# Expert stage: 160 fixed places per expert and overflow blocks, in place of every expert over its whole group

## What was changed

Each token is now put into XB twice, once for each of its two experts. An expert has 160 fixed places; assignments beyond those go to 31 overflow blocks of 128 places, given out by count of the expert. The expert stage runs 63 units: 32 experts on 160 rows each (128 + 32), and 31 overflow blocks on 128 rows each, placed between the experts. The weights of an overflow block are fetched by indirect DMAs whose row numbers come from the routing; for a block without an expert these numbers lie beyond the bounds, and nothing is to be fetched, nor is its result stored. The matmuls of all 31 blocks are run all the same. PE's down product of the last 32 rows puts four column quarters into four partition groups. The product is no longer weighted in stage d: stage e gathers two rows per token and multiplies each by its weight (w1, w2). Three sets of weight buffers replace two, and the first three are loaded in stage c. The rows of XB and the overflow rows of YB are set to zero during stage b. Routing is done once, for 16 tiles together, with ranks by a matmul with a triangular matrix; the attention half of the output projection takes 4 matmuls over 128 partitions in place of 8 over 64.

```diff
-CAPG = 640
-NSLOT = 4 * CAPG
-OOB = 4096.0
-NCH = CAPG // 128
+CAP = 160
+REM = CAP - 128
+NJ = 128 // REM
+NOV = 31
+SOV = NEXP * CAP
+NSLOT = SOV + NOV * 128
+NWB = 3
+BIGI = 20000.0
...
+def expert_units():
+
+    units = [("e", 0)]
+    for e in range(1, NEXP):
+        units.append(("e", e))
+        units.append(("o", e - 1))
+    return units
...
+        def sp_store_fixed(sp, e):
+
+            u = XU_POS["e", e]
+            b = e % 2
+            sp.wait_ge(d_yA, dn_act(DN0[u + 1]))
+            sp.wait_ge(d_yV, dn_dve(DN0[u + 1]))
+            r0 = e * CAP
+            sp.dma_start(out=YB[r0:r0 + 128, :], in_=ysm[b]).then_inc(ym_st[b], 16)
+            w = D // NJ
+            for j in range(NJ):
+                sp.dma_start(out=YB[r0 + 128:r0 + CAP, j * w:(j + 1) * w], in_=ysr[b][j * REM:(j + 1) * REM, 0:w]).then_inc(ym_st[b], 16)
+
+        def sp_load_rows(sp, u):
+            kind, k = XU[u]
+            b = u % 3
+            if u >= 3:
+                sp.wait_ge(d_tp, u - 2)
+            if kind == "e":
+                sp.dma_start(out=xs[b][:, 0, :], in_=XB[k * CAP:k * CAP + 128, :]).then_inc(d_xs[b], 16)
+                sp.dma_start(out=xs[b][0:REM, 1, :], in_=XB[k * CAP + 128:(k + 1) * CAP, :]).then_inc(d_xs[b], 16)
+            else:
+                r0 = SOV + k * 128
+                sp.dma_start(out=xs[b][:, 0, :], in_=XB[r0:r0 + 128, :]).then_inc(d_xs[b], 16)
...
+            pe.matmul(pf[5][:, :], lhsT=ltb, rhs=AB.rearrange("p t e -> p (t e)"), start=True, stop=False)
+            ins = None
+            for t in range(NTO - 1):
+                n = NTO - 1 - t
+                ins = pe.matmul(pf[5][:, (t + 1) * 32:512].rearrange("p (t e) -> p t e", e=32), lhsT=onesb,
+                                rhs=AB[:, t:t + 1, :].broadcast_to([128, n, 32]), start=False, stop=(t == NTO - 2))
+            ins.then_inc(c_rk, 1)
...
+        def pe_d_transposes(pe, u):
+            kind, k = XU[u]
+            b = u % 3
+            nstat = sum(2 if XU[q][0] == "e" else 1 for q in range(b, u + 1, 3))
+            pe.wait_ge(d_xs[b], 16 * nstat)
+            if u > 0:
+                pe.wait_ge(d_xTA, u)
+            ins = None
+            for c in range(8):
+                ins = pe.transpose(out=pb[0][:, c * 128:(c + 1) * 128], in_=xs[b][:, 0, c * 128:(c + 1) * 128], identity=identb)
+            if kind == "e":
+                if k > 0:
+                    pe.wait_ge(d_xTV, k)
                 for c in range(8):
-                    ins = pe.transpose(out=pb[n % 2][:, c * 128:(c + 1) * 128], in_=xs[:, ch, c * 128:(c + 1) * 128], identity=identb)
-                ins.then_inc(d_tp, 1)
-
-        def pe_d_gu(pe, ex, k):
-            b = ex % 2
-            n0, n1, fc = gu_steps[k]
-            s = ex * 8 + k
-            if k == 0:
-                pe.wait_ge(d_w[0][b], 16 * (ex // 2 + 1))
-                pe.wait_ge(d_w[1][b], 16 * (ex // 2 + 1))
-                if ex % 8 == 0:
-                    pe.wait_ge(d_xTA, 2 * (ex // 8 + 1))
-                    pe.wait_ge(d_xTV, 3 * (ex // 8 + 1))
+                    ins = pe.transpose(out=pb[1][:, c * REM:(c + 1) * REM], in_=xs[b][0:REM, 1, c * 128:(c + 1) * 128], identity=identb[0:REM, 0:REM])
+            ins.then_inc(d_tp, 1)
+
+        def pe_d_gu(pe, u, half):
+
+            kind, k = XU[u]
+            s = 2 * u + half
+            if kind == "e":
+                wg, wu, n = wgb[k % NWB], wub[k % NWB], CAP
+            else:
+                wg, wu, n = ogb[k % 2], oub[k % 2], 128
+            if half == 0:
+                if kind == "e":
+                    pe.wait_ge(d_w[k % NWB], 48 * (k // NWB + 1))
+                    pe.wait_ge(d_xTV, k + 1)
+                else:
+                    pe.wait_ge(d_ow[k % 2], 128 * (k // 2 + 1))
+                pe.wait_ge(d_xTA, u + 1)
             if s >= 2:
                 pe.wait_ge(d_hid, s - 1)
-            pg, pu = pf[2 * (s % 2)], pf[2 * (s % 2) + 1]
-            mm_chain(pe, pg[:, 0:n1 - n0], [(wgb[b][:, c, fc * 128:(fc + 1) * 128], xTg[:, c, n0:n1]) for c in range(8)])
-            mm_chain(pe, pu[:, 0:n1 - n0], [(wub[b][:, c, fc * 128:(fc + 1) * 128], xTg[:, c, n0:n1]) for c in range(8)]).then_inc(d_gu, 1)
-
-        def pe_d_dn(pe, ex, k):
-            b = ex % 2
-            ch, cg = k // 2, k % 2
-            s = ex * 10 + k
-            if k == 0:
-                pe.wait_ge(d_w[2][b], 16 * (ex // 2 + 1))
-                pe.wait_ge(d_hid, 8 * (ex + 1))
+            ins = None
+            for j in range(2):
+                fc = 2 * half + j
+                bank = pf[2 * (s % 2) + j]
+                mm_chain(pe, bank[:, 0:n], [(wg[:, c, fc * 128:(fc + 1) * 128], xT[u % 2][:, c, 0:n]) for c in range(8)])
+                ins = mm_chain(pe, bank[:, 256:256 + n], [(wu[:, c, fc * 128:(fc + 1) * 128], xT[u % 2][:, c, 0:n]) for c in range(8)])
+            ins.then_inc(d_gu, 1)
+
+        def pe_dn_free(pe, s):
             if s >= 2:
-                pe.wait_ge(d_y, s - 1)
-            mm_chain(pe, pf[4 + s % 2][:, :], [(hid[b][:, fc, ch * 128:(ch + 1) * 128], wdb[b][:, fc, cg * 512:(cg + 1) * 512]) for fc in range(4)]).then_inc(d_dn, 1)
+                if s % 2 == 0:
+                    pe.wait_ge(d_yA, s // 2)
+                else:
+                    pe.wait_ge(d_yV, s // 2)
+
+        def pe_d_dn(pe, u):
+            kind, k = XU[u]
+            wd = wdb[k % NWB] if kind == "e" else odb[k % 2]
+            pe.wait_ge(d_hid, 2 * (u + 1))
+            for cg in range(2):
+                s = DN0[u] + cg
+                pe_dn_free(pe, s)
+                mm_chain(pe, pf[4 + s % 2][:, :], [(hid[u % 2][:, fc, 0:128], wd[:, fc, cg * 512:(cg + 1) * 512]) for fc in range(4)]).then_inc(d_dn, 1)
+
+        def pe_d_dn_rem(pe, u):
+
+            kind, k = XU[u]
+            if kind != "e":
+                return
+            s = DN0[u] + 2
+            w = D // NJ
+            pe_dn_free(pe, s)
+            ins = None
+            for fc in range(4):
+                for j in range(NJ):
+                    ins = pe.matmul(pf[4 + s % 2][j * REM:(j + 1) * REM, 0:w], lhsT=hid[u % 2][:, fc, 128:CAP],
+                                    rhs=wdb[k % NWB][:, fc, j * w:(j + 1) * w], start=(fc == 0), stop=(fc == 3))
+            ins.then_inc(d_dn, 1)
...
         def pe_stage_d(pe):
-            for g in range(4):
-                pe_d_transposes(pe, g)
-                for k in range(8):
-                    pe_d_gu(pe, 8 * g, k)
-                for el in range(8):
-                    ex = 8 * g + el
-                    for k in range(10):
-                        if el < 7 and k < 8:
-                            pe_d_gu(pe, ex + 1, k)
-                        pe_d_dn(pe, ex, k)
+            pe_d_transposes(pe, 0)
+            for u in range(len(XU) + 1):
+                if u < len(XU):
+                    pe_d_gu(pe, u, 0)
+                if u > 0:
+                    pe_d_dn(pe, u - 1)
+                if u < len(XU):
+                    pe_d_gu(pe, u, 1)
+                if u + 1 < len(XU):
+                    pe_d_transposes(pe, u + 1)
+                if u > 0:
+                    pe_d_dn_rem(pe, u - 1)
...
+        def dve_d_hid(dve, u, half):
+            s = 2 * u + half
+            n = CAP if XU[u][0] == "e" else 128
+            dve.wait_ge(d_sg, s + 1)
+            if half == 0 and u >= 2:
+                dve.wait_ge(d_dn, DN0[u - 1])
+            gu = pfa[:, (s % 2) * 1024:(s % 2) * 1024 + 1024].rearrange("p (j c) -> p j c", j=2)
+            dve.tensor_tensor(out=hid[u % 2][:, 2 * half:2 * half + 2, 0:n], in0=sgb[s % 2][:, :, 0:n], in1=gu[:, :, 256:256 + n],
+                              op=ALU.mult).then_inc(d_hid, 1)
...
+        def pool_load_weights(pool, e):
+            b = e % NWB
+            if e >= NWB:
+                pool.wait_ge(d_dn, DN0[XU_POS["e", e - NWB] + 1])
+            pool.dma_start(out=wgb[b].rearrange("p (a c) n -> p a (c n)", a=2), in_=ewg[e].rearrange("(p a c) n -> p a (c n)", a=2, c=4)).then_inc(d_w[b], 16)
+            pool.dma_start(out=wub[b].rearrange("p (a c) n -> p a (c n)", a=2), in_=ewu[e].rearrange("(p a c) n -> p a (c n)", a=2, c=4)).then_inc(d_w[b], 16)
+            pool.dma_start(out=wdb[b], in_=ewd[e].rearrange("(c p) n -> p c n", p=128)).then_inc(d_w[b], 16)
+
+        def pool_load_overflow(pool, k, bgu, bdn):
+
+            b = k % 2
+            if k >= 2:
+                pool.wait_ge(d_dn, DN0[XU_POS["o", k - 2] + 1])
+            gv = ewg.rearrange("e (p a c) n -> (e p a) (c n)", a=2, c=4)
+            uv = ewu.rearrange("e (p a c) n -> (e p a) (c n)", a=2, c=4)
+            dv = ewd.rearrange("e f n -> (e f) n")
+            for j in range(2):
+                pool.indirect_dma_start(out=ogb[b][:, 4 * j:4 * j + 4, :].rearrange("p c n -> p (c n)"), out_offset=None, in_=gv,
+                                        in_offset=bass.IndirectOffsetOnAxis(ap=wix[:, k, j:j + 1], axis=0),
```

(113 more changed lines are left out.)

543 lines of the change are left out of this document (306 added, 237 removed).

## What the kernel has to compute

```python
h = h + mixed @ w_out[l]
u = _rmsnorm(h, norm2_w[l])
# _hier_moe(u)
g_logits = hf @ wg + bg;  g_sel = argmax(g_logits);  g_w = softmax(g_logits)[rows, g_sel]
e_sel_logits = (einsum('td,gde->tge', hf, we) + be)[rows, g_sel]
top_v, top_i = lax.top_k(e_sel_logits, 2)
weights = g_w[:, None] * softmax(top_v)
expert = g_sel[:, None] * 8 + top_i
# per chosen expert: (silu(x @ w_gate[e]) * (x @ w_up[e])) @ w_down[e], weighted, summed
h = h + moe
return _rmsnorm(h, final_norm_w)
```

## The kernel as it stood

| | |
|---|---|
| time, median of 3 runs | 3058.31 us (3048.29 to 3091.28) |
| the profiled execution | 3045.4 us, its span 3043.6 us |
| span of the 8 cores | 3017.2 to 3043.6 us |
| PE busy | 2095.7 us (69%) |
| DVE busy | 1119.7 us (37%) |
| ACT busy | 834.7 us (27%) |
| POOL busy | 627.8 us (21%) |
| weight loads (ewg, ewu, ewd) | 96 of 1024.0 KB written |
| idle of the first transposes of a group (L946) | 128.8 us |

### Its profile

One profiled execution on the slowest core, in us unless ns is written; L12 is line 12 of the kernel. 1 busy time (PEld: TensorE's weight loads), 2 busy tenths in 40 slices (PEclk: granted clock), 3 DMA queues, 4 the chain that ended last, 5 costly groups with the idle time before them and its releaser, 6 DMA issues.

```text
span 3043.6 us, 40194 instructions; the slowest of 8 cores (3017.2 to 3043.6 us)
## 1 busy us (share of the span) xinstructions
PE 2095.7 (69%) x12308; PEld 1115.8 (37%) x12308; DVE 1119.7 (37%) x2334; ACT 834.7 (27%) x1699; POOL 627.8 (21%) x803
## 2 busy tenths in 40 slices
PE   1788788775337776665476764699599599869910
PEld 0344444442124444420133333355255255435500
DVE  0224444423434454469022224144244334424433
ACT  1344444453645555420011110111011011011112
POOL 0224434321114443333000003100000000100022
PEclk9779898886555555555555555799799799979965
DMA  9212111110141112310611211877678847747645
GB/s 188 56 42 60 49 48 60 44 46 16 57 117 29 48 51 74 77 42 20 153 52 56 65 42 53 139 119 117 121 111 123 151 70 125 123 96 125 98 170 195
DMA packets 194314, 261.00 MB, mean 86 GB/s; under 512 B 27803, under 2 KB 151835, under 8 KB 194108
## 3 DMA queue, kind: packets, MB, share of 16 engines
q0 software_dynamic: 90048, 121.91, 24.1%
q1 hardware_dynamic: 104060, 136.53, 15.4%
HBM read 307.62 MB, written 60.01 MB: 121 GB/s over the span
## 4 chain that ended last, share of the span: by engine, by line
PE 52%; DVE 11%; issue 10%; DMA 10%; ACT 7%; SPq 5%; POOL 5%; DVEq 1%; ACTq 0%; POOLq 0%
PE pf L474 41%; DMA arena<-WB 3%; DVE arena L1479 2%; DMA arena<-H 2%; POOL arena L1740 2%; DMA arena<-VS 2%; PE pb L849 2%; PE pf L828 2%; PE pf L672 1%; ACT arena L1182 1%; PE pf L810 1%; POOL arena L1671 1%; POOL arena L1715 1%; PE pf L908 1%; SPq L496 1%
## 5 line engine op out<-in xcount | busy, mean ns | idle before, releaser
L474 PE MATMUL pf<-arena 128*128 128x512 bf16 (+5 forms) x7552 | 1433.4, 351 | 150.5 <-ACT arena L1017 66.5
L474 PEld LDWEIGHTS pf<-arena 128*128 128x128 bf16 (+2 forms) x7552 | 679.0, 110 | 869.8 <-issue 406.4
L1233 ACT ACTIVATE arena<-pf 128x512 f32<-128x512 f32 (+1 forms) x256 | 111.9, 437 | 690.8 <-PE pf L474 689.6
L1593 DVE TENSOR_TENSOR arena<-arena,pf 128x512 bf16<-128x512 f32 (+1 forms) x256 | 124.5, 488 | 469.5 <-ACT arena L1233 372.3
L1182 ACT ACTIVATE arena<-pf,arena 128x384 bf16<-128x384 f32 x384 | 201.5, 577 | 132.8 <-PE pf L810 132.8
L1740 POOL TENSOR_TENSOR arena<-arena 128x384 bf16<-128x384 bf16 x192 | 174.7, 910 | 298.7 <-ACT arena L1182 298.5
L828 PE MATMUL pf<-arena 128*65 128x128 bf16 x1152 | 179.9, 307 | 70.2 <-POOL arena L1740 52.5
L1612 DVE SCALAR_TENSOR_TENSOR arena<-pf,arena 128x512 f32<-128x512 f32 x280 | 209.6, 749 | 37.4 <-PE pf L474 32.2
L828 PEld LDWEIGHTS pf<-arena 128*65 128x65 bf16 x1152 | 113.1, 157 | 135.6 <-issue 132.5
L1778 POOL DMA_DIRECT2D arena<-ewd x32 | 24.3, 758 | 668.2 <-PE pf L474 668.2
L810 PE MATMUL pf<-arena 64*128 64x128 bf16 x1152 | 97.3, 301 | 32.9 <-DVE arena L1454 32.9
(11 more groups left out here) (187 smaller groups left out, 2090.2 us busy)
## 6 DMA issues: line engine op xcount, KB each, us to landing
arena<-ewg POOLq DMA_DIRECT2D x32, 1024.0 KB, 15.3
arena<-ewu POOLq DMA_DIRECT2D x32, 1024.0 KB, 19.6
arena<-ewd POOLq DMA_DIRECT2D x32, 1024.0 KB, 9.9
arena<-xw SPq DMA_DIRECT2D x48, 512.0 KB, 4.2
arena<-VS SPq DMA_DIRECT2D x92, 130.0 KB, 3.3
arena<-KS SPq DMA_DIRECT2D x92, 128.0 KB, 3.1
YB<-arena SPq DMA_DIRECT2D x4, 2560.0 KB, 18.1
H<-arena SPq DMA_DIRECT2D x16, 512.0 KB, 2.9
```

The costliest lines, as they stand in the source:

```text
L474: ins = pe.matmul(out, lhsT=l, rhs=r, start=(j == 0), stop=(j == n - 1))
L1233: act.activation(out=sgb[s % 2][:, 0:n1 - n0], in_=pf[2 * (s % 2)][:, 0:n1 - n0], func=AF.Silu).then_inc(d_sg, 1)
L1593: dve.tensor_tensor(out=hid[ex % 2][:, fc, n0:n1], in0=sgb[s % 2][:, 0:n1 - n0], in1=pf[2 * (s % 2) + 1][:, 0:n1 - n0], op=ALU.mult).then_ ...
```

## Timing with the edit

Faster: a run takes 9.8% less time than it did.

The changed kernel takes 2754.98 us (median of 4 executions: 2750.87, 2751.91, 2758.06 and 2860.43); its ratio to the kernel before is 0.9018, 95% interval 0.8972 to 0.9065: about 300 us, or 9.8%, faster. In some executions (2860.43 us is one) the cores of one die show a lower granted clock and a longer span than those of the other; the ratios leave them out, and where an experiment has hardly any others, the cores of the other, undisturbed die are read.

The account below looks back on a forecast made before the run. It took the expert stage to be PE-bound before and DMA-bound after; 3058 - 262 (experts) - 98 (output tiles) + 20 (tail) + 10 (last stage) + 10 (zeroing in the attention stage) = 2738, so 2740 us, range 2610 to 2900.

Parts of the forecast that it names:

- the experts' part: Expert stage: 992 us before, about 730 us after, saving 262 us.
- the output stage's: Output projection and routing: 98 us saved in 16 tiles, about 20 us added by the tail; net forecast -78 us.
- the cost of the closing stage: Last stage: gathering twice instead of once adds about 10 us.
- What bounds the expert stage now: Expert stage: DMAs, which do not shrink, bound it at about 700 us, 730 us with a sinking clock.
- the 992 us that it called PE's: Expert stage before the change, 1912.00 to about 2904 us: PE-bound, mostly filled by 747.6 + 134.5 us of matmuls.
- PE's need: Expert stage: 8.9 us per expert, 5.9 us per overflow block; 470 us, some 520 us with waits for xT copies.
- The DMA work: Expert stage: 87 weight loads, 91 MB, 580 us; extra XB reads and YB stores, 40 MB, 115 us.
- 30 us for a clock that sinks: Expert stage: 700 us of DMAs become 730 us because the clock sinks while PE waits.
- The strongest way to the other side: Expert stage: 248 overflow fetches move bytes though blocks are empty, 560 us more DMA, kernel about 3250 us; slower given 0.09.
- the eight matmuls fewer per tile: Output stage: eight fewer matmuls of 448 ns save 3.6 us in each of 16 tiles.
- routing out of the loop: Output stage: taking routing out of the tile loop saves about 2.5 us in each of 16 tiles.
- the tail: Routing after the output tiles, 52 us before: about 20 us more of serial wide operations.

## Looking back

### Why the prediction was nearly right, and where its terms were off

**The time.** 2740 us were forecast, faster with 0.86; 2755 us were measured, a ratio of 0.9018. That the total is this close is partly luck: of the gain, the experts' part was put 47 us too high and the output stage's 36 us too low, the cost of the closing stage was put 18 us too low, and these misses cancelled to a good part.

**What bounds the expert stage now: right.** The forecast said that the matmuls would shrink to about half and that the DMAs of the unchanged 3 MB per expert would set the time. This is the main cause of the 215 us there, most of the whole gain: the stage was PE's (busy for 868 of its 1003 us), PE's work fell to 503 us, and the stage is now the time of its transfers, 698 us at a DMA share of 1.01 between 1862 and 2560 us, plus a start and an end. With 29 of the 31 overflow blocks left out, which takes away PE's and POOL's work for them, the kernel took 2682.68 us: only 72 us less, PE waited 348 us for weights and the DMAs wrote 189 GB/s as before. With all but the first nine weight loads left out, the stage took 542 to 555 us in place of 765 to 770 us on the die whose clock was 1.00. So there removing bytes pays, and removing matmuls hardly does. The kernel's own time did not show it, 2756.53 us, because on the other die, at a clock of 0.80 to 0.86, PE by itself took 23.6 us for a pair of expert and overflow block, as long as the DMAs had. This second limit right beside the first was in no term of the forecast.

**A gain that the forecast did not name.** 110 of the 992 us that it called PE's were not matmuls. Before the change PE waited four times, 127 us in all, for the rows' weights (WB) at the start of a group; after it there is one such wait, 55 us for the first rows. The forecast replaced the whole 992 us, so its number holds them, its account does not.

**Sizes in the expert stage.** PE's need, 8.9 + 5.9 us for a pair and some 520 us with waits (16.5 us a pair), was 15.95 us a pair when nothing else held it up. The DMA work, 580 + 115 = 695 us from the rate of the first window and of the last stage, was 591 + 122 = 713 us. The Trainium skill, page "DMA: Bandwidth & Descriptors", section "Where 436 GB/s comes from", gives about 358 GB/s of HBM for each core. Here 182 MB of float32 weights read, 19 MB of rows and 21 MB of results in 698 us are 318 GB/s, near it and below it; no run here shows whether it is HBM that sets the rate.

**What failed there: the start and the end of the stage, put at nothing.** The sum let the DMAs be full from the beginning and end with the stage, so it had 700 us, and 30 us for a clock that sinks. They were full for 698 us, but only from 55 us after the start, and 34 us of PE's work followed the last load. At the start three buffers were loaded already, a load waits until the first expert is done, that expert waited 18 us for DVE to zero the overflow buffers (25 us of memsets), and POOL issued 16 overflow fetches of 1.3 us before the load. Without the fetches the first load went out 41 to 42 us after the start; with the zeroing and the fetches put behind it, 22 to 23 us. But then only this one load came earlier, and the kernel took 2759.78 us, so how much of the 55 us can be had is open. The 30 us for the clock covered a third of these 89 us in number, not in kind.

**The empty overflow blocks: right.** The strongest way to the other side was that their weight fetches move bytes, 560 us (the total given for it, 3250 us, is not its own sum: 2740 + 560 is 3300). They don't: 91.39 MB came through the weight queue with them and 91.25 MB without, the fetches were 4-byte packets, and the kernel without any of them took 2712.78 us, 42 us less by the medians (1.2% by the ratios), 23 us of it packets and 10 to 14 us the start. This was measured with empty blocks; what a filled one costs, no run shows.

**The output stage: the step that failed is the clock.** The forecast gave the eight matmuls fewer per tile 3.6 us, 448 ns each, at the clock of 0.50 (1.2 GHz) that the whole stage had had, and 2.5 us for routing out of the loop: 98 us. The kernel before with only these matmuls changed (4 over 128 partitions in place of 8 over 64, for each half of the columns) had a granted clock of 0.69, a mixture of 1.2 and 2.4 GHz, though PE was less busy than before; the sixteen wide matmuls that stay took 0.33 us each in place of 0.45 us, a tile fell from 23.5 to 17.1 us in the mean and the stage by 99 us, where the forecast had 58. So this small part of the diff, with the experts left as they were, gives a third of the whole gain. The routing's 2.5 us a tile came nearly as forecast (17.1 to 15.0 us, in the mean). Part of it was given back: the tail took about 15 us more (forecast 20), and the nine loads issued at the start of the stage made the second and third tile wait 19.5 and 9.6 us for OTS, the attention's output. With those loads behind the tiles the way to the last scatter shrank by 33 us, and 13 us came back as a later start of the expert stage. The forecast had moved these loads as if for nothing.

**The closing stage: mis-sized.** Two gathers in place of one were put at 10 us and cost 28 us (127.1 to 154.7 us). The second gather is 16 x 128 rows of 4 KB, 8.4 MB, and at the 217 GB/s of the window that is 39 us; that the bytes cause it is argued from the rates, not tested, and the DMA share there was only 0.62.

### What to carry to other kernels

When the change shortens the engine that bounds a stage, add up the transfers that stay, at the rate and share of a full window: that sum was good to 3% here, and what was missed was the time before the stream is full and after it ends. Then ask of every load that is moved ahead of a barrier whose transfers it now stands in front of. And price matmuls at both clock levels when a change alters their shape: here the matmuls saved were worth 58 us, and the clock that came with them some 41 us more. When a limit is taken away and the kernel's time stays, look at the two dies apart: another limit may lie right beside it.

### What the runs showed of the hardware

- Matmuls over 64 partitions went with a lower clock. With 24 wide matmuls per tile, 16 of them over 64 partitions, the granted clock was 0.50 at 71% PE busy; with 16, all over 128 partitions, it was 0.69 at 60% busy. Number and shape changed together, so which of the two does it is open.
- Indirect fetches whose rows lie out of bounds still send packets: 4 bytes each, 144 for a fetch of 128 rows, some 35,700 in the stage. They took 23 us of the 16 engines by the difference of two runs, about 10 ns each. The profile page's HBM total does not see that they are empty: it says 524.43 MB read with them and 329.40 MB without, the 195 MB of 31 experts' weights that no packet carried.
- Larger packets did not make the weights faster. The 96 loads before took 64.3% of 1003 us, 6.7 us each; the 87 after took at most 591/87 = 6.8 us each, empty packets included, though two thirds now go in longer rows.
- In a stage of short matmuls with no DMA limit, the cores of one die ran at a clock of 1.00 and those of the other at 0.80 to 0.86 (1862 to 2300 us), with gaps in their stream of matmuls, 15.95 against 23.6 us for the same work. The Trainium skill, page "TensorE: Matmul & The Clock Gate", section "Part 1: The HAM clock gate", describes a peak-current limit that takes a whole die to 13/16 of the clock once three of its cores run dense matmuls. The level of 0.81 is near what these windows show; the loss of time, a factor of 1.48, is larger than the 1.23 that 13/16 would give, the other die was not limited under the same work, and no run here isolates the cause.
